# Folding partial sums before the turn, and two rope products side by side, in a decoder step on eight cores

## The chip, the cores and the metric

The kernel runs on all 8 cores of one Trainium2 chip, the same program on each, with its own slice of the tokens. TensorE (PE) multiplies, VectorE (DVE) and ScalarE (ACT) move and scale what it leaves in PSUM, GpSimd (POOL) starts small transfers and does some elementwise work, and SyncE (SP) starts the large weight transfers. The metric is the device time of one execution, in microseconds, on the slowest core.

## The reference

One step of a hybrid decoder layer for 512 prompt tokens and 8 sequences of 4 sampled tokens, width 2048, all in float32. What bears on the change is the low-rank query, the scores and the query of the memory attention:

```python
z = h @ w_in                                            # h = RMSNorm(x)
q = (rms_norm(z[..., :512], q_norm_g) @ w_q_up).reshape(B, S, 8, 128 + 64)
q_abs = jnp.einsum('bshd,rhd->bshr', q[..., :128], w_uk)   # against the 256 latent numbers of a key
q_pe = apply_rope(q[..., 128:], pos)                       # against its 64 rope numbers
s = (jnp.einsum('bqhr,bkr->bhqk', qa, kv_c)
     + jnp.einsum('bqhd,bkd->bhqk', qp, k_pe)).astype(jnp.float32) * MLA_SCALE
...
q = (h @ w_mem_q).reshape(B, S, MEM_HEADS, MEM_HD)          # memory attention, 4 heads of 128
s = jnp.einsum('bshd,bmhd->bhsm', q, mk).astype(jnp.float32) * (MEM_HD ** -0.5)
```

Ahead of them stand the norms, behind them softmax, values, a spatial gating branch (u and v), the output projection, the memory attention and a squared-ReLU MLP of width 8192.

## The kernel before, in words

Each core works on 64 prompt tokens and 4 sampled ones, the sampled ones repeated to fill 32 rows, so that three groups (`GR`) of 32 rows (`TW`) stand for its tokens. All weights come as a stream of 188 loads of mostly 1 MB (`STREAM` gives the order by name and count), which SP starts in that order into a fixed ring of slots in SBUF (`raw`). A load without a fresh slot waits until PE has multiplied the load that was in the slot before; PE counts these in the semaphore `used`. SP does this in line: what waits holds up all that stand behind it. PE waits for a load's landing in `weights`.

With only 32 rows per group a product would use a quarter of the array's columns. So `k_parts` and `whole` give four products of 32 columns to the four column quarters, "a quad": each takes another piece of the contraction (`k_parts`) or of the output (`whole`). After `k_parts` the four quarters of PSUM hold partial sums of the same 32 rows, in four bands of 32 partitions, which have yet to be added. `FOLD` is a constant matrix of four stacked 32x32 identities that adds them.

PE's program is written out by hand. Small products that other engines have to follow up are laid between weight loads, so that a load covers the follow-up. The names for these, in the order of the program: `v_load(i)` (one of 8 loads of v, 128-row products with a few quads behind), `turn_parts` (the place where the low-rank query is folded and turned from rows to columns), the `qup` loads (`w_q_up`), the turning of keys (`kv_t`) and of queries (`qh_t`), `qabs`, `prompt_scores(g)` for four groups of 128 score rows, `past_turn` and `past_scores` for the paged cache, `u_load(i)`, `mem_load` (memory keys and values, 128-row products) and `turn_parts` again for the memory query.

`prompt_scores(g)` adds three products in one PSUM bank: two over 128 latent rows (line L1175) and one over 64 rope rows (L1176), which fills half of the array's rows. Rope rows of keys (`KRT`) and queries (`QPP`) lie in partitions 0 to 63.

A `u_load` writes PSUM banks that v's sums were in, so `u_load(0)` waits on `v_gelu`, two ACT instructions that read them. On ACT these stand behind the four exponentials of the scores, each of which waits for a maximum from DVE:

```python
for g in range(4):
    act.wait_ge(s_bias, g + 1)
    signal(run(PR[:, g, :], PR[:, g, :], ACT.Exp, bias=st("nb", g), scale=MLA_SCALE, accum_out=st("sum", g)), s_exp)
act.wait_ge(used, until("v"))
for j in range(2):
    signal(run(V[:, NBLK * j:NBLK * j + NBLK], PSUM[:, V_BANK[j], :], ACT.Gelu_apprx_tanh, scale=st("rx")), v_gelu)
```

## Time and profile before

| what | value |
|---|---|
| three timed runs | 666.3, 691.48, 712.27 us; median 691.48 us |
| the profiled execution | 667.9 us |
| its span on the slowest core (core 0), first to last instruction | 666.3 us |
| spans of the eight cores | 659.9 to 666.3 us |
| outside the span | 1.6 us |
| bytes moved by one core | 211.84 MB |

The rows quoted below are of core 0 of this profiled execution, in microseconds from its span's start. The chip records one float32 product as two instructions, so a count of x8 in a row of the trace is four products of the program. DMA share is the mean busy share of the core's 16 DMA engines.

### The profile page before, as it was taken

The page shows a single profiled execution, that of the slowest core. Times are in us where ns is not written, and L with a number is a line of the kernel's source. Part 1 is how long each engine was busy: PE and PEld are TensorE (multiplying, and loading weights), DVE is VectorE, ACT ScalarE, POOL GpSimd, SP SyncE. Part 2 cuts the span into 40 slices and gives each one's busy share as a digit, 9 for nine tenths or more (in the row PEclk, how much of TensorE's full clock was granted, in tenths as well). Part 3 has the DMA queues.
Part 4 walks back from the last instruction along what each step waited for, and adds up shares of the span by engine and source line. Part 5 has one row for each costly group of instructions (what it writes and reads, how often), then busy time and mean ns, then how long its engine had stood idle before and what let it go on. Part 6 is the DMA issues. An engine that isn't in the chain of part 4 may idle for free.

```text
span 666.3 us, 11553 instructions; the slowest of 8 cores (659.9 to 666.3 us)
## 1 busy us (share of the span) xinstructions
PE 644.2 (97%) x5426; PEld 250.1 (38%) x5426; DVE 94.2 (14%) x167; ACT 82.2 (12%) x161; POOL 24.9 (4%) x36
## 2 busy tenths in 40 slices
PE   5999999999999999999999999999999999999985
PEld 3663554465343435443233333333333333222221
DVE  1952122323115210022000000000000000000002
ACT  2302112432103100122002011010010000000001
POOL 0002201000004000000000000000000000000000
PEclk9999899999999999999999999999999999999998
DMA  8999999869999999979999999999999999999992
GB/s 256 328 329 283 316 324 338 284 209 290 321 321 335 339 341 346 335 263 292 335 342 340 342 341 322 346 333 345 340 333 331 335 343 341 336 334 342 341 338 108
DMA packets 33567, 211.84 MB, mean 318 GB/s; under 512 B 3676, under 2 KB 7776, under 8 KB 9584
## 3 DMA queue, kind: packets, MB, share of 16 engines
q1 hardware_dynamic: 31456, 199.77, 89.2%
q0 software_dynamic: 1824, 11.17, 5.1%
q8 instruction: 42, 0.69, 0.4%
q10 hardware_dynamic: 240, 0.17, 0.1%
q14 instruction: 5, 0.04, 0.0%
HBM read 209.96 MB, written 1.14 MB: 317 GB/s over the span
## 4 chain that ended last, share of the span: by engine, by line
PE 85%; DMA 12%; DVE 1%; SPq 1%; ACT 0%; issue 0%; DVEq 0%
PE psum L1071 46%; DMA weights_raw<-in_w_stream 10%; PE psum L1061 8%; PE psum L1001 5%; PE psum L1034 5%; PE psum L1014 3%; PE psum L1049 2%; PE psum L1421 2%; PE psum L1080 2%; DMA x_blocks<-in_x_blocks 1%; PE psum L1038 1%; PE psum L1126 1%; PE psum L1175 1%; PE psum L1262 1%; PE psum L1197 1%; PE psum L1022 1%
## 5 line engine op out<-in xcount | busy, mean ns | idle before, releaser
L1071 PE MATMUL psum<-weights_raw,acts_packed_t 128*32 128x512 f32 x696 | 79.0, 593 | 0.0
L1071 PE MATMUL psum<-weights_raw_after,acts_packed_t 128*32 128x512 f32 x648 | 72.9, 593 | 0.0
L1071 PE MATMUL psum<-weights_raw,hidden_t 128*32 128x512 f32 x600 | 68.0, 593 | 2.1 <-DMA weights_raw<-in_w_stream 2.0
L1071 PE MATMUL psum<-weights_raw_after,hidden_t 128*32 128x512 f32 x504 | 57.2, 593 | 2.8 <-DMA weights_raw_after<-in_w_stream 2.7
L926 DVE TENSOR_TENSOR x_rows<-x_rows,psum 128x512 f32<-128x512 f32 x6 | 4.1, 688 | 349.6 <-PE psum L1071 341.3
L1071 PEld LDWEIGHTS psum<-weights_raw,acts_packed_t 128*32 128x32 f32 x696 | 21.9, 110 | 48.9 <-issue 48.9
L1071 PEld LDWEIGHTS psum<-weights_raw_after,acts_packed_t 128*32 128x32 f32 x648 | 20.5, 110 | 46.8 <-issue 46.8
L1071 PEld LDWEIGHTS psum<-weights_raw,hidden_t 128*32 128x32 f32 x600 | 18.6, 110 | 48.1 <-issue 39.9
L1071 PEld LDWEIGHTS psum<-weights_raw_after,hidden_t 128*32 128x32 f32 x504 | 15.6, 110 | 41.9 <-issue 33.0
L1001 PE MATMUL psum<-weights_raw,x_sets_scaled 128*128 128x320 f32 x96 | 26.9, 434 | 1.7 <-DVE x_sets_scaled L730 1.7
L504 ACT ACTIVATE square_junk<-x_rows 128x512 bf16<-128x512 f32 x9 | 5.7, 630 | 181.4 <-DVE x_rows L926 173.3
L690 ACT ACTIVATE hidden_rows<-psum,row_stats 128x512 f32<-128x512 f32 x12 | 7.4, 685 | 127.4 <-PE psum L1071 127.4
L1071 PE MATMUL psum<-weights_raw_more,acts_packed_t 128*32 128x512 f32 x192 | 21.9, 593 | 0.0
L1001 PEld LDWEIGHTS psum<-weights_raw,x_sets_scaled 128*128 128x128 f32 x96 | 18.1, 190 | 9.6 <-DVE x_sets_scaled L730 2.3
L1061 PE MATMUL psum<-weights_raw_after,mem_scaled 128*128 128x512 f32 x48 | 21.4, 598 | 0.0
L1034 PE MATMUL psum<-weights_raw,x_chunk_scaled 128*128 128x512 f32 x40 | 20.2, 652 | 0.0
L1001 PE MATMUL psum<-weights_raw,x_chunk_scaled 128*128 128x320 f32 x32 | 11.6, 514 | 6.0 <-DVE x_chunk_scaled L726 6.0
L1071 PE MATMUL psum<-weights_raw_mem,hidden_t 128*32 128x512 f32 x144 | 16.6, 593 | 0.4 <-DMA weights_raw_mem<-in_w_stream 0.4
L1071 PE MATMUL psum<-weights_raw_more,hidden_t 128*32 128x512 f32 x144 | 16.6, 593 | 0.0
L1071 PE MATMUL psum<-weights_raw_mem,acts_packed_t 128*32 128x512 f32 x144 | 16.6, 593 | 0.0
L486 POOL TENSOR_TENSOR y_rows<-x_rows,final_gain_rows 128x512 f32<-128x512 f32 x1 | 1.3, 1269 | 348.5 <-DVE x_rows L926 348.5
L1061 PE MATMUL psum<-weights_raw,mem_scaled 128*128 128x512 f32 x32 | 14.1, 595 | 0.0
(310 smaller groups left out, 585.6 us busy)
## 6 DMA issues: line engine op xcount, KB each, us to landing
weights_raw<-in_w_stream SPq DMA_DIRECT2D x75, 1024.0 KB, 24.0
weights_raw_after<-in_w_stream SPq DMA_DIRECT2D x55, 1024.0 KB, 24.9
weights_raw_more<-in_w_stream SPq DMA_DIRECT2D x22, 1024.0 KB, 21.7
weights_raw_mem<-in_w_stream SPq DMA_DIRECT2D x12, 1024.0 KB, 25.6
weights_raw_mixer<-in_w_stream SPq DMA_DIRECT2D x7, 1024.0 KB, 27.3
weights_raw_sums<-in_w_stream SPq DMA_DIRECT2D x7, 1024.0 KB, 23.8
x_blocks<-in_x_blocks SPq DMA_DIRECT2D x3, 1024.0 KB, 13.4
weights_raw<-in_w_qup SPq DMA_DIRECT2D x4, 768.0 KB, 11.8
```

Of the source, the lines that this page charges most:

```text
L690: signal(run(HR[:, g, :], PSUM[:, UP_BANK[i % 2][g], :], ACT.Relu, scale=st("x3", g)), hr_out)
L1001: mm(PSUM[:, KV_BANK[m], 0:KVW], XO[:, m - 1, k, :] if m else XC[:, k, :], w[:, q, 0:KVW], start=k == 0, stop=k == KD - 1)
L1014: out = mm(PSUM[TW * j:TW * j + TW, banks[g], :], acts(TILES * i + j, g), w[:, j, :], start=first, stop=last)
L1022: last = mm(PSUM[:, bank, at:at + TW], t[:, g, P * c:P * c + P], FOLD[:, 0:TW], start=True, stop=True)
L1034: mm(PSUM[:, V_BANK[j], :], XC[:, k, :], w[:, 2 * q + j, :], start=k == 0, stop=k == KD - 1)
L1038: last = mm(PSUM[TW * j:TW * j + TW, VS_BANK, 0:VSW], XS[:, k, :], w[:, 2 * q + j // 2, VSW * (j % 2):VSW * (j % 2) + VSW], start=k == 0, ...
L1049: last = mm(PSUM[TW * j:TW * j + TW, U_BANK[g], 0:VSW], own(k, g), w[:, 2 * q + j // 2, VSW * (j % 2):VSW * (j % 2) + VSW], start=k == 0, ...
L1061: last = mm(PSUM[:, banks[mb], :], MEMX[:, k, P * mb:P * mb + P], w[:, q, :], start=k == 0, stop=k == KD - 1)
L1071: out = mm(PSUM[TW * j:TW * j + TW, banks[g], :], t[:, k, TW * g:TW * g + TW], w[:, j, :], start=first, stop=last)
L1080: last = tp(PSUM[:, bank, P * m:P * m + P], src[:, P * m:P * m + P], ident)
L1126: last = mm(PSUM[TW * j:TW * j + TW, QUP_BANK[g], 0:2 * QW], QT[:, k, TW * g:TW * g + TW], w[:, j, 0:2 * QW], start=k == 0, stop=k == QUP_ ...
L1421: out = mm(PSUM[TW * j:TW * j + TW, bank, :], t[:, k, TW * g:TW * g + TW], w[:, j, :], start=first, stop=last)
```

## The change

Three things are changed, and the order of PE's program with them.

The low-rank query: instead of twelve products of 128x32 that fold and turn at once (`turn_parts`), one quad adds the partial sums (`fold_parts`: `FOLD` is now the stationary side, 512 columns stream through, and the four column quarters take the three groups and the first once more), DVE copies the result out of PSUM (`ZQF`), and four 128x128 transposes turn it (`turn_folded`). Between the two PE steps stands `v_load(1)`, and behind the second `v_load(2)`, which stood behind the `qup` loads before. The gains are applied by one DVE instruction where there were three.

The memory query likewise: `fold_parts`, `mem_load("mv", 1)`, `turn_folded`, with a DVE copy (`QMF`) between.

The rope rows: keys and queries are copied out of PSUM to partitions 0 to 63 or 64 to 127 (the keys to both, the odd score groups' queries to the upper half), and `prompt_scores` takes two groups: first their four latent products, then their two rope products, one in each half of the array's rows and each into its group's own PSUM bank. The later v loads move up by one place, and none stands between the two pairs of score groups any more.

```diff
-STREAM = (("kv", 4), ("q", 4), ("v", 2), ("qup", 4), ("v", 6), ("u", 8), ("out_c", 8), ("out_a", 8), ("mk", 2), ("mq", 4),
+STREAM = (("kv", 4), ("q", 4), ("v", 3), ("qup", 4), ("v", 5), ("u", 8), ("out_c", 8), ("out_a", 8), ("mk", 2), ("mq", 4),
...
-        KRT = region("rope_t", [ROPE, SEQ + TW], 20992)
+        KRT = region("rope_t", [P, SEQ + TW], 20992)
+        ZQF = region("q_low_rows", [P, NBLK], 68608)
-        QPP = region("q_rope_prompt", [ROPE, HEADS * QP], 27264)
+        QPP = region("q_rope_prompt", [P, HEADS * QP], 27264)
+        QMF = region("mem_q_rows", [P, NBLK], 103744)
...
-            act.wait_ge(qm_t, 1)
-            signal(nc.scalar.copy(QMT[:, :, :].rearrange("p j (g t) -> p j g t", g=GR), grouped(QMT_BANK)), qmt_out)
+            act.wait_ge(qm_t, 2)
+            signal(nc.scalar.copy(QMT[:, :, :], tiles(QMT_BANK, w=P)[:, :, 0:RW]), qmt_out)
...
             dve.wait_ge(zq_t, 1)
-            for g in range(GR):
-                signal(tt(QT[:, :, TW * g:TW * g + TW], tiles(ZQ_T_BANK, at=P * g), wide(G[:, GAINS["q"]:GAINS["q"] + 4], 4, TW),
-                          ALU.mult), qt_out)
+            signal(copy(ZQF[:, :], PSUM[:, ZQ_F_BANK, :]), zq_out)
+            dve.wait_ge(zq_t, 2)
+            signal(tt(QT[:, :, :], tiles(ZQ_T_BANK, w=P)[:, :, 0:RW], wide(G[:, GAINS["q"]:GAINS["q"] + 4], 4, RW), ALU.mult), qt_out)
...
             dve.wait_ge(kv_t, 1)
-            signal(copy(KRT[:, 0:SEQ], PSUM[0:ROPE, KVT_BANK[2], :]), kv_t_dve)
+            for at in (0, ROPE):
+                signal(copy(KRT[at:at + ROPE, 0:SEQ], PSUM[0:ROPE, KVT_BANK[2], :]), kv_t_dve)
...
-                signal(copy(heads(QPP[:, :].rearrange("p (h t) -> p h t", h=HEADS), m, 2), t[:, :, 0:2, :]), qp_out)
+                for odd, at in enumerate((0, ROPE)):
+                    signal(copy(heads(QPP[at:at + ROPE, :].rearrange("p (h t) -> p h t", h=HEADS), m, 2)[:, odd:4:2, :, :],
+                                t[:, odd:4:2, 0:2, :]), qp_out)
...
+            dve.wait_ge(qm_t, 1)
+            signal(copy(QMF[:, :], PSUM[:, QMF_BANK, :]), qm_out)
...
-            def turn_parts(t, bank, s):
-                for g in range(GR):
-                    for c in range(4):
-                        at = P * g + TW * c
-                        last = mm(PSUM[:, bank, at:at + TW], t[:, g, P * c:P * c + P], FOLD[:, 0:TW], start=True, stop=True)
+            def fold_parts(t, bank, s):
+                for tile in range(TILES):
+                    last = mm(PSUM[TW * tile:TW * tile + TW, bank, :], FOLD[:, 0:TW], t[:, tile % GR, :], start=True, stop=True)
+                last.then_inc(s, 1)
+            def turn_folded(t, bank, s):
+                for c in range(4):
+                    last = tp(PSUM[:, bank, P * c:P * c + P], t[:, P * c:P * c + P], ident)
                 last.then_inc(s, 1)
...
-            turn_parts(ZQP, ZQ_T_BANK, zq_t)
+            fold_parts(ZQP, ZQ_F_BANK, zq_t)
             v_load(1)
+            pe.wait_ge(zq_out, GR + 1)
+            turn_folded(ZQF, ZQ_T_BANK, zq_t)
+            v_load(2)
             pe.wait_ge(zq_sum, 1)
...
-            def prompt_scores(g):
-                w = slice(P * g, P * g + P)
-                out = PSUM[:, SCORE_BANK[g], :]
-                for r in range(RT):
-                    mm(out, QAP[:, r, w], KT[:, r, 0:SEQ], start=r == 0, stop=False)
-                mm(out, QPP[:, w], KRT[:, 0:SEQ], start=False, stop=True).then_inc(scored, 1)
+            def prompt_scores(*groups):
+                for g in groups:
+                    for r in range(RT):
+                        mm(PSUM[:, SCORE_BANK[g], :], QAP[:, r, P * g:P * g + P], KT[:, r, 0:SEQ], start=r == 0, stop=False)
+                for g, at in zip(groups, (0, ROPE)):
+                    mm(PSUM[:, SCORE_BANK[g], :], QPP[at:at + ROPE, P * g:P * g + P], KRT[at:at + ROPE, 0:SEQ],
+                       start=False, stop=True).then_inc(scored, 1)
...
-            prompt_scores(0)
-            prompt_scores(1)
-            v_load(6)
-            prompt_scores(2)
-            prompt_scores(3)
+            prompt_scores(0, 1)
+            prompt_scores(2, 3)
             v_load(7)
...
             pe.wait_ge(rooted, ROOTED["m"])
-            turn_parts(QMP, QMT_BANK, qm_t)
+            fold_parts(QMP, QMF_BANK, qm_t)
             mem_load("mv", 1, MV_BANK)
+            pe.wait_ge(qm_out, GR + 1)
+            turn_folded(QMF, QMT_BANK, qm_t)
```

On PE, from the first v load to the `qup` loads, the program before (`q_low_parts` are the partial sums, `x_chunk_scaled` and `x_samples` the operands of a v load, `q_low_t` that of `qup`):

```order
L1034 MATMUL psum<-weights_raw_more,x_chunk_scaled 128x512 x4
L1038 MATMUL psum<-weights_raw_more,x_samples 32x256 x8
L1022 MATMUL psum<-consts_sb,q_low_parts 128x32 x12
L1034 MATMUL psum<-weights_raw,x_chunk_scaled 128x512 x4
L1038 MATMUL psum<-weights_raw,x_samples 32x256 x8
L1117 MATMUL psum<-consts_sb,q_low_square_sums 32x2 x12
L1126 MATMUL psum<-weights_raw,q_low_t 32x384 x48
```

The same stretch of the changed program (`q_low_rows` is what DVE copies out):

```order
L1046 MATMUL psum<-weights_raw_more,x_chunk_scaled 128x512 x4
L1050 MATMUL psum<-weights_raw_more,x_samples 32x256 x8
L1028 MATMUL psum<-q_low_parts,consts_sb 32x512 x4
L1046 MATMUL psum<-weights_raw,x_chunk_scaled 128x512 x4
L1050 MATMUL psum<-weights_raw,x_samples 32x256 x8
L1034 MATMUL psum<-consts_sb,q_low_rows 128x128 x4
L1046 MATMUL psum<-weights_raw,x_chunk_scaled 128x512 x4
L1050 MATMUL psum<-weights_raw,x_samples 32x256 x8
L1132 MATMUL psum<-consts_sb,q_low_square_sums 32x2 x12
L1141 MATMUL psum<-weights_raw,q_low_t 32x384 x48
```

The twelve small products have become a quad and four transposes, with one v load between these and one more ahead of the sums of squares.

On PE at the prompt scores, the program before (`q_abs_prompt` with `latent_t` are the latent products, `q_rope_prompt` with `rope_t` the rope products):

```order
L1175 MATMUL psum<-latent_t,q_abs_prompt 128x512 x2
L1176 MATMUL psum<-rope_t,q_rope_prompt 128x512
L1175 MATMUL psum<-latent_t,q_abs_prompt 128x512 x2
L1176 MATMUL psum<-rope_t,q_rope_prompt 128x512
L1034 MATMUL psum<-weights_raw,x_chunk_scaled 128x512 x4
L1038 MATMUL psum<-weights_raw,x_samples 32x256 x8
L1175 MATMUL psum<-latent_t,q_abs_prompt 128x512 x2
L1176 MATMUL psum<-rope_t,q_rope_prompt 128x512
L1175 MATMUL psum<-latent_t,q_abs_prompt 128x512 x2
L1176 MATMUL psum<-rope_t,q_rope_prompt 128x512
```

And the changed program there, from the v load ahead of the scores to the one behind them:

```order
L1046 MATMUL psum<-weights_raw,x_chunk_scaled 128x512 x4
L1050 MATMUL psum<-weights_raw,x_samples 32x256 x8
L1197 MATMUL psum<-latent_t,q_abs_sample 32x4 x2
L1197 MATMUL psum<-rope_t,q_rope_sample 32x4
L1190 MATMUL psum<-latent_t,q_abs_prompt 128x512 x4
L1193 MATMUL psum<-rope_t,q_rope_prompt 128x512 x2
L1190 MATMUL psum<-latent_t,q_abs_prompt 128x512 x4
L1193 MATMUL psum<-rope_t,q_rope_prompt 128x512 x2
L1046 MATMUL psum<-weights_raw,x_chunk_scaled 128x512 x4
L1050 MATMUL psum<-weights_raw,x_samples 32x256 x8
```

The v load between the second and the third score group has gone ahead of the scores, and the rope products stand in pairs.

## Rows read from the trace of the kernel before

**Rows 1.** The page: DMA's mean busy share in 40 slices, in tenths.

```profile
DMA  8999999869999999979999999999999999999992
```

**Rows 2.** Chain that ended last, its end: start, us, what.

```profile
613.69 34.92 DMA weights_raw<-in_w_stream
648.65 10.55 PE psum L1071 x96
```

**Rows 3.** Engine PE's waits from 60 to 590 us, the largest: total, times, longest.

```profile
PE psum L1208 <- DVE past_t L824: 0.5, 1, 0.5
```

**Rows 4.** Stages: length, busy us by engine (instructions), then granted clock, DMA share, GB/s.

```profile
60.00:120.00 60.00, 60.00 (x398) 30.21 (x395) 12.10 (x35) 7.92 (x18) 8.49 (x13) 0.97 1.00 326
120.00:180.00 60.00, 59.42 (x730) 32.48 (x733) 19.11 (x52) 19.73 (x43) 0.56 (x1) 1.00 0.81 269
180.00:285.00 105.00, 105.00 (x705) 44.44 (x702) 19.54 (x27) 13.82 (x25) 9.06 (x7) 1.00 1.00 336
285.00:305.00 20.00, 19.64 (x149) 8.78 (x151) 4.33 (x12) 3.45 (x11) 0.00 (x0) 1.00 0.74 261
305.00:590.00 285.00, 285.00 (x2618) 87.49 (x2614) 4.20 (x7) 18.26 (x32) 0.59 (x1) 1.00 1.00 336
65.00:75.00 10.00, 10.00 (x86) 5.91 (x89) 1.67 (x5) 0.76 (x2) 0.10 (x1) 0.83 0.99 332
```

**Rows 5.** The DMA queue's own waits: total, times, longest.

```profile
SPq L402 <- PE psum L1071: 255.4, 107, 7.1
...
SPq L373 <- DMA out_mv<-mem_v_rows: 7.1, 1, 7.1
```

**Rows 6.** The same chain around the two turns and in the MLP.

```profile
49.20 5.15 PE psum L1014 x48
...
65.01 2.79 PE psum L1022 x24
...
254.70 2.60 PE psum L1022 x24
...
404.57 2.71 PE psum L1071 x24
407.28 0.59 PE psum L1080 x4
407.87 36.19 PE psum L1071 x336
```

**Rows 7.** The same chain at the prompt scores and behind them.

```profile
110.28 1.91 PE psum L1175 x4
112.19 1.05 PE psum L1176 x2
...
123.81 3.63 PE psum L1034 x8
127.44 1.00 PE psum L1038 x16
128.44 1.46 PE psum L1197 x12
```

**Rows 8.** DVE behind the fourth score group, timeline: start, us, instruction.

```profile
123.85 0.69 DVE L817 TENSOR_TENSOR probs<-psum,consts_sb 128x512 f32<-128x512 f32 x1 [1.37 <-PE psum L1176]
...
125.30 0.15 DVE L819 TENSOR_SCALAR row_stats<-row_stats 128x1 f32<-128x1 f32 x1
```

**Rows 9.** ACT behind the fourth score group, timeline.

```profile
125.48 0.72 ACT L564 ACTIVATE probs<-probs,row_stats 128x512 f32<-128x512 f32 x1 [2.15 <-DVE row_stats L819]
...
126.32 1.28 ACT L569 ACT_TABLE_LOAD   x1
128.51 1.27 ACT L569 ACTIVATE v_rows<-psum,row_stats 128x512 f32<-128x512 f32 x2 [0.91 <-PE psum L1038]
```

**Rows 10.** DVE behind the key turn, timeline.

```profile
88.38 0.68 DVE L791 COPY rope_t<-psum 64x512 f32<-64x512 f32 x1 [2.81 <-PE psum L1141]
```

**Rows 11.** DMA issues from 40 to 120 us: KB, median us to landing.

```profile
out_kv<-latent_rows POOLq DMA_DIRECT2D x1, 80.0 KB, 16.2
```

More of the change, by code:

```diff
@@ L346, in trunk @@
         V_BANK, VS_BANK, VS_FOLD_BANK = (0, 1), 2, 2
-        ZQ_T_BANK, Q_STAT_BANK, QUP_BANK = 3, 7, (4, 5, 6)
+        ZQ_F_BANK, ZQ_T_BANK, Q_STAT_BANK, QUP_BANK = 6, 3, 7, (4, 5, 6)
         KVT_BANK, QN_BANK, QR_BANK, QABS_BANK = (3, 4, 5, 7), (6, 3), (4, 5), ((7, 6), (3, 4))
@@ L355, in trunk @@
         MK_BANK, MV_BANK, X2_BANK, X2_FOLD_BANK = (6, 7), (0, 1), (2, 3, 1), 5
-        MQ_BANK, MKT_BANK, QMT_BANK = (4, 2, 3), (2, 3), 5
+        MQ_BANK, MKT_BANK, QMF_BANK, QMT_BANK = (4, 2, 3), (2, 3), 4, 5
         MS_BANK, PMT_BANK, OM_BANK, MO_BANK = (6, 7), (2, 3), (4, 2), (5, 6, 7)
@@ L532, in _ @@
             root(st("kv", n=SETS), st("kv", n=SETS), KV)
-            act.wait_ge(qt_out, GR)
-            signal(run(ZSQ[:, :, :].rearrange("p c (g t) -> p g c t", g=GR),
-                       PSUM[:, ZQ_T_BANK, 0:GR * P].rearrange("p (g c t) -> p g c t", g=GR, c=4), ACT.Square), zq_sq)
+            act.wait_ge(qt_out, 1)
+            signal(run(ZSQ[:, :, :], tiles(ZQ_T_BANK, w=P)[:, :, 0:RW], ACT.Square), zq_sq)
             act.wait_ge(q_stat, 1)
@@ L790, in _ @@
             dve.wait_ge(kv_t, 1)
-            signal(copy(KRT[:, 0:SEQ], PSUM[0:ROPE, KVT_BANK[2], :]), kv_t_dve)
+            for at in (0, ROPE):
+                signal(copy(KRT[at:at + ROPE, 0:SEQ], PSUM[0:ROPE, KVT_BANK[2], :]), kv_t_dve)
             for r in range(RT):
                 signal(copy(KT[:, r, SEQ:SEQ + TW], PSUM[:, KVT_BANK[3], TW * r:TW * r + TW]), kv_t_dve)
-            signal(copy(KRT[:, SEQ:SEQ + TW], PSUM[0:ROPE, KVT_BANK[3], TW * RT:TW * RT + TW]), kv_t_dve)
+            signal(copy(KRT[0:ROPE, SEQ:SEQ + TW], PSUM[0:ROPE, KVT_BANK[3], TW * RT:TW * RT + TW]), kv_t_dve)
             dve.wait_ge(qh_t, 1)
@@ L1120, in _ @@
             pe.wait_ge(kv_out, SETS)
-            pe.wait_ge(qt_out, GR)
+            pe.wait_ge(qt_out, 1)
             for k in range(QUP_LOADS):
@@ L1128, in _ @@
                 last.then_inc(used, 1)
-            v_load(2)
+            v_load(3)
             pe.wait_ge(kv_ready, SETS)
@@ L1143, in _ @@
             last.then_inc(kv_t, 1)
-            v_load(3)
+            v_load(4)
             pe.wait_ge(q_roped, 2)
             pe.wait_ge(kv_t_act, RT)
-            pe.wait_ge(kv_t_dve, 4)
+            pe.wait_ge(kv_t_dve, 5)
             for m in range(2):
@@ L1155, in _ @@
             last.then_inc(qh_t, 1)
-            v_load(4)
+            v_load(5)
             pe.wait_ge(qn_out, 2)
-            pe.wait_ge(qp_out, 4)
+            pe.wait_ge(qp_out, 6)
             pe.wait_ge(ld_uk, 16)
@@ L1165, in _ @@
                 last.then_inc(qabs, 1)
-            v_load(5)
+            v_load(6)
             pe.wait_ge(qa_act, 4)
             pe.wait_ge(qa_dve, 4)
-            def prompt_scores(g):
-                w = slice(P * g, P * g + P)
-                out = PSUM[:, SCORE_BANK[g], :]
-                for r in range(RT):
-                    mm(out, QAP[:, r, w], KT[:, r, 0:SEQ], start=r == 0, stop=False)
-                mm(out, QPP[:, w], KRT[:, 0:SEQ], start=False, stop=True).then_inc(scored, 1)
+            def prompt_scores(*groups):
[5 more added lines that the diff above has]
+                       start=False, stop=True).then_inc(scored, 1)
             for part in range(RT + 1):
                 last = mm(PSUM[0:S32, NEW_BANK, 0:TS], QAS[:, part, :] if part < RT else QPS[:, :],
-                          KT[:, part, SEQ:SEQ + TS] if part < RT else KRT[:, SEQ:SEQ + TS], start=part == 0, stop=part == RT)
+                          KT[:, part, SEQ:SEQ + TS] if part < RT else KRT[0:ROPE, SEQ:SEQ + TS], start=part == 0, stop=part == RT)
             last.then_inc(sn, 1)
-            prompt_scores(0)
-            prompt_scores(1)
-            v_load(6)
-            prompt_scores(2)
-            prompt_scores(3)
+            prompt_scores(0, 1)
+            prompt_scores(2, 3)
             v_load(7)
```

## The prediction, made blind

> **What bounds the kernel now.** I read the end of the chain of waits first. A load of weights that was issued at 613.69 us lands 34.92 us later, at 648.61, and PE starts on it at 648.65; what follows is 10.55 us of products and the final norm [rows 2]. So the last loads are used the moment they land: the end hangs on the stream of weights. That alone would make any saving on PE worthless. The page's DMA line says otherwise: the share dips in slices 8, 9 and 18 of 40 [rows 1]. By stages it is 1.00 from 60 to 120 us, 0.81 from 120 to 180, 1.00 from 180 to 285, 0.74 from 285 to 305 and 1.00 from there to 590 [rows 4]. The missing shares are 0.19 x 60 = 11.4 us and 0.26 x 20 = 5.2 us in which the stream stood still. It stood for PE: what the queue that starts the loads waits for is products, 255.4 us in 107 pieces for L1071 alone, that is for slots to come free [rows 5] (most of that is harmless, since at a share of 1.00 earlier loads are still under way). And PE in its turn is busy without a break: from 60 to 180 us 119.42 of 120 us, from 180 to 285 all of it, from 305 to 590 all of it [rows 4], and its largest wait between 60 and 590 is 0.5 us, for DVE, so it never waits for weights there [rows 3].
>
> So there are two regimes. Up to 305 us PE is late, loads lie ready, the slots are full and the stream pauses until PE frees one. From 305 us the stream never pauses and needs a fixed time for what is left. The end is therefore the moment at which the stream stops pausing (305 us) plus a constant, and that moment is set by PE. Every microsecond that PE saves before about 290 us ends the pauses a microsecond sooner, as long as there is pause left to give up: 11.4 us for what is saved before 180 us, 5.2 us more for what is saved between. All three edits lie there.
>
> **The change part by part.** *The low-rank query.* Before, the twelve small products cost 2.79 us here and 2.60 us in the memory attention [rows 6], each 128x32 with a 128-column operand to be loaded; for this one I take the middle, 2.70. Now a quad of 512 columns: six of them take 5.15 us, 0.86 each. And four 128x128 transposes: 0.59 us [rows 6]. That is 1.45 us, and 1.25 us saved (1.15 to 1.34 by the two readings). What is added is off PE: DVE copies 128x512 out of PSUM, and like the 0.69 us of the same shape [rows 8] this lies under `v_load(1)`, which is 3.63 + 1.00 = 4.63 us on PE [rows 7]. Gains, squares and sums of squares follow the transposes under `v_load(2)`, as they followed the twelve products under `v_load(1)`. Were that cover gone, the copy would cost its 0.7 us and no more.
>
> *The memory query.* 2.60 us against the same 1.45. Its neighbours are 128-column products, so the quad brings a change of shape in and out. Its price: three quads behind the transposes take 2.71 us, three in the run behind them 36.19 / 14 = 2.59 [rows 6], so 0.13 us. I take 1.0 us saved (0.9 to 1.15). The copies on DVE and ACT lie under memory loads of eight products of 128x512, at 3.63 / 4 = 0.91 us each [rows 7] 7.3 us a load.
>
> *The rope products.* A group of scores takes 1.91 us for two latent products and 1.05 us for one rope product [rows 7], four groups 11.84 us. Now a pair takes four latent products, the shape of a v load's first four, 3.63 us [rows 7], and two rope products in different halves of the rows. No row of the trace shows two products in two halves of the rows at once. Bounds from the nearest rows: if they run together, a pair's two cost one, 1.05 us; if one after the other, the second adds half of 1.91, 0.96 us. A pair is then 4.68 or 5.64 us, four groups 9.36 or 11.28, the saving 2.48 or 0.56 us. A loss is excluded, since the same products are done with fewer changes of shape. I take 2.48, because the quads show the like in the other direction: four products in four quarters of the columns take 0.86 us [rows 6], while one such product over the whole width takes 3.63 / 4 = 0.91 [rows 7]; halves of the rows lie nearer to that than to a queue.
>
> [...]
>
> *What the halves cost elsewhere.* DVE copies the keys' rope rows twice, 0.68 us more [rows 10], and the queries' in four pieces instead of two. Both lie under a v load of 4.63 us that PE does in between; the later step would have to wait only if DVE's work there grew past that, and then by the excess.
>
> *The v load that is gone from between the pairs* is a term of its own. It gave DVE and ACT time for the first two groups' softmax. Now the last two groups are ready together, and PE needs 4.63 us for `v_load(7)` and 1.46 us for `past_turn(0)` [rows 7], together 6.1 us, before `u_load(0)`, which waits for the two v activations on ACT. What stands ahead of these on ACT and DVE, counted from the last score group: two groups on DVE at 1.60 us each (123.85 to 125.45) [rows 8], the last exponential 0.84 us (125.48 to 126.32), a table load of 1.28 us, and the activations' own 1.27 us [rows 9]: 3.20 + 0.04 + 0.03 + 0.84 + 1.28 + 1.27 = 6.66 us. Before it was one group, and ACT even stood 0.91 us waiting for PE [rows 9]. So PE waits some 0.6 us for ACT there, where it didn't (0 if the rope products run one after the other, since the third group is then early; up to 0.7). Behind it on PE is everything, so it counts in full.
>
> The order of the loads changes by one v load ahead of four `qup` loads. With PE not waiting for weights between 60 and 590 us [rows 3] that moves nothing, and each load still waits for the same one to leave its slot.
>
> Sum: 1.25 + 1.0 + 2.48 - 0.6 = 4.1 us. Of it 3.1 us are saved before 130 us and can come out of the 11.4 us of pause, 1.0 us out of the 5.2. Against the profiled execution's 667.9 us (span 666.3 and 1.6 outside) this gives **663.8 us**. The three timed runs have their median at 691.48, 23.6 above the profiled one, and no row of the profile says what took that; 666.3 us, the lowest, is 1.6 below it.
>
> **The rivals.** *The rope halves queue up.* Then 1.25 + 1.0 + 0.56 - 0 = 2.8 us and 665.1 us. For it: half the rows did not make a rope product cheaper, 1.05 us against 0.96 for a latent one. Against it: the quads.
>
> *The stream has a pace of its own.* If the pauses at 120 to 180 and 285 to 305 us are made up anyhow, for instance because all cores' transfers share one memory and run slower where none pauses, the saving stays on PE as more loads lying ready: 667.9 us. For it: with the share at 1.00 the rate is 326 GB/s in one stage and 336 in two others [rows 4], so it isn't a constant. Against it: 0.81 and 0.74 go with 269 and 261 GB/s, so pauses do cost bytes.
>
> *Slower: the store that holds the queue.* At the end of the second pause the queue of weights waits 7.1 us for the store of memory values (out_mv) before it may reuse their place [rows 5], with all later loads behind it. The store lands fast because the engines are half idle then; in a full stretch a store of 80 KB took 16.2 us [rows 11]. If the stream comes to that point with no pause left, the store takes 9.1 us longer and the loads behind it start that much later: 667.9 - 4.1 + 9.1 = 672.9 us. It turns the sign from 7.1 + 4.1 = 11.2 us of landing on. Against it: PE, which releases the store, is to gain more (4.1 us) than the loads before it (3.1).
>
> [...]
>
> **How the numbers follow.** 0.53 for the forecast (its own range 662.5 to 665), 0.13 for the lower clock gone as well, 0.13 for the halves in a queue, 0.16 for the stream's own pace, 0.05 for the store. All but the store lie between 662 and 668; with the 0.3% by which executions differ the lower end is 660. At the upper end a median of runs as spread as those shown would be 691.48 - 4.1 = 687.4, and I can't tell from the profile how the next ones will lie, so the range goes to 689 to hold it and the store as well. Two per cent, about what a measurement of this kernel can tell from no change, is 13.4 us, and no case reaches it against a like execution: 0.06 faster, 0.91 within, 0.03 slower, the odd ones for the spread of the runs.
>
> **What would show it.** In the profile of the changed kernel: a quad and four transposes of 0.86 and 0.59 us at both places; two rope products whose starts are some nanoseconds apart, and pairs of 4.7 us; a wait of PE for ACT at the first u load of some 0.6 us; the DMA share from 120 to 180 us up by 3 us' worth and from 285 to 305 by 1; the end of the second pause 4 us sooner, at some 301 us. It is wrong if the pauses end no sooner, if a rope pair takes 5.6 us, or if another wait has come up on PE before 300 us.

## The result, and the profile after

| what | before | changed |
|---|---|---|
| runs | 10: 666.3 to 712.27 us | 10: 661.01 to 787.85 us |
| median of all of them | 691.7 us | 688.43 us |
| the undisturbed ones | 666.3, 666.3, 667.02, 667.26 us | 661.01, 661.37, 662.28, 662.38 us |
| ratio of these, with its 95% interval | | 0.9926 (0.9908 to 0.9943) |
| profiled execution, and its span on the slowest core | 667.9, 666.3 us | 661.31, 659.7 us |
| mean span of its eight cores | 662.5 us | 656.7 us |

The change makes the kernel faster by 0.74% (0.57 to 0.92), 4.9 us of 666.7. In the other six runs of the changed kernel some cores were granted 0.95 of the clock or less and took 25 us and more longer; six of the kernel before took 691 us and more, and these set both medians.

The rows are of core 6, the slowest one now, unless another is named. The page's DMA line has the same dips as [rows 1], shallower: slice 8 is 9 where it was 8, slice 9 is 6 as before, slice 18 is 8 where it was 7 (and slice 19 is 8, not 9, since the slices are shorter):

```profile
DMA  8999999969999999988999999999999999999992
```

The chain of waits (start, us, what) at the two folds and at the score pairs, against [rows 6, 7]:

```profile
65.60 0.86 PE psum L1028 x8
...
71.09 0.59 PE psum L1034 x4
...
109.42 3.63 PE psum L1190 x8
113.05 1.06 PE psum L1193 x4
114.11 3.63 PE psum L1190 x8
117.74 1.11 PE psum L1193 x4
...
250.29 1.00 PE psum L1028 x8
...
258.35 0.44 PE psum L1034 x4
```

A quad and four transposes take 0.86 + 0.59 = 1.45 us at the low-rank query and 1.00 + 0.44 = 1.44 us at the memory query, where twelve products took 2.79 and 2.60. The two rope products of a pair take 1.06 and 1.11 us together, as long as one did; in the trace they start 7 ns apart (112.977 and 112.984 us).

PE's waits from 60 to 590 us (total, times, longest), against [rows 3], all of them now:

```profile
PE psum L1061 <- ACT v_rows L571: 0.5, 1, 0.5
PE psum L1223 <- DVE past_t L829: 0.5, 1, 0.5
PE psum L1427 <- DVE mem_v_rows L965: 0.4, 1, 0.4
```

The first is new: it is the one of the first u load for the v activations. The second is that of [rows 3]; the third was there before too (L1410, 0.4 us).

The stages, as [rows 4]:

```profile
60.00:120.00 60.00, 60.00 (x404) 28.90 (x397) 15.60 (x41) 7.93 (x18) 8.51 (x13) 1.00 1.00 333
120.00:180.00 60.00, 58.90 (x756) 32.31 (x758) 18.64 (x53) 20.18 (x43) 0.56 (x1) 1.00 0.89 286
180.00:285.00 105.00, 105.00 (x690) 43.04 (x683) 22.01 (x34) 14.84 (x30) 9.07 (x7) 1.00 1.00 337
285.00:305.00 20.00, 19.64 (x161) 8.28 (x162) 5.13 (x9) 4.03 (x11) 0.59 (x1) 1.00 0.77 260
305.00:590.00 285.00, 285.00 (x2626) 87.27 (x2622) 0.87 (x2) 16.20 (x28) 0.00 (x0) 1.00 1.00 338
```

Since the cores differ, the pauses are better read as means of all eight: the share from 120 to 180 us rose from 0.816 to 0.872, that from 285 to 305 from 0.780 to 0.851. That is 3.4 us of pause less in the first stretch and 1.4 in the second, 4.8 us together.

The saving on PE itself is read from where its steps start. On core 1, the kernel before (timeline: start, us, instruction), first the fold, the first u load, the memory fold and the memory values:

```profile
65.19 2.87 PE L1022 MATMUL psum<-consts_sb,q_low_parts 128*128 128x32 f32 x24
...
128.39 1.07 PE L1049 MATMUL psum<-weights_raw,x_chunk_scaled 128*32 128x256 f32 x16
...
253.08 2.76 PE L1022 MATMUL psum<-consts_sb,mem_q_parts 128*128 128x32 f32 x24
...
294.36 1.97 PE L1410 MATMUL psum<-mem_probs_t,mem_v_rows 128*128 128x64 f32 x16 [0.36 <-DVE mem_v_rows L958]
```

The same places on core 1 of the changed kernel:

```profile
63.30 1.04 PE L1028 MATMUL psum<-q_low_parts,consts_sb 128*32 128x512 f32 x8
...
123.30 1.07 PE L1061 MATMUL psum<-weights_raw,x_chunk_scaled 128*32 128x256 f32 x16 [0.53 <-ACT v_rows L571]
...
248.09 1.06 PE L1028 MATMUL psum<-mem_q_parts,consts_sb 128*32 128x512 f32 x8
...
288.23 1.97 PE L1427 MATMUL psum<-mem_probs_t,mem_v_rows 128*128 128x64 f32 x16 [0.36 <-DVE mem_v_rows L965]
```

From the fold to the first u load: 63.20 us before, 60.00 now. From one fold to the other: 187.89 and 184.79. From the memory fold to the memory values: 41.28 and 40.14. So PE saved 3.1 to 3.2 us at the low-rank query and the scores, the new wait included, and 1.14 at the memory query, 4.24 in all. The other cores show the same to 0.03 us, but for core 0 of the kernel before, whose first piece is 64.89 us: that is the lower-clock piece of [rows 4], 1.69 us.

The store of the memory values holds the queue as long as before (7.1 us in [rows 5]):

```profile
SPq L376 <- DMA out_mv<-mem_v_rows: 7.4, 1, 7.4
```

And the end of the chain is again a load used as it lands, with 10.71 us of products behind it, as in [rows 2] (behind 590 us PE does wait for weights, 5.3 us in all on this core, 3.4 to 5.5 us on the eight):

```profile
607.57 34.30 DMA weights_raw<-in_w_stream
641.87 0.04 issue
641.91 10.71 PE psum L1083 x96
```

### The profile page after: what moved, and what is told of

The parts are those of the page before. It is cut to its first block, busy times and chain, and to the rows that moved or that the text cites. A ratio compares the mean times of both kernels' runs of the same rounds, so it can differ in the third digit from the quotient of the medians.

```text
span 659.7 us, 11508 instructions; the slowest of 8 cores (653.9 to 659.7 us)
## 1 busy us (share of the span) xinstructions
PE 637.4 (97%) x5402; PEld 244.6 (37%) x5402; DVE 96.6 (15%) x170; ACT 82.3 (12%) x161; POOL 25.0 (4%) x36
## 3 DMA queue, kind: packets, MB, share of 16 engines
HBM read 209.96 MB, written 1.14 MB: 320 GB/s over the span
## 4 chain that ended last, share of the span: by engine, by line
PE 85%; DMA 11%; DVE 2%; ACT 1%; issue 0%; SPq 0%; DVEq 0%
PE psum L1083 47%; PE psum L1073 8%; PE psum L1008 6%; DMA weights_raw<-in_w_stream 5%; DMA weights_raw_sums<-in_w_stream 5%; PE psum L1046 4%; PE psum L1021 3%; PE psum L1061 2%; PE psum L1438 2%; PE psum L1092 2%; PE psum L1141 1%; DMA weights_raw<-in_w_kv 1%; PE psum L1190 1%; PE psum L1277 1%; PE psum L1050 1%; PE psum L1212 1%
## 5 line engine op out<-in xcount | busy, mean ns | idle before, releaser
L1046 PE MATMUL psum<-weights_raw,x_chunk_scaled 128*128 128x512 f32 x40 | 18.3, 601 | 0.0
```

The source lines that it names most:

```text
L1046: mm(PSUM[:, V_BANK[j], :], XC[:, k, :], w[:, 2 * q + j, :], start=k == 0, stop=k == KD - 1)
```

## The experiments

My theory for these runs: PE's time counts in full up to the end of the last pause of the stream, and behind it not, since loads lie ready there; two products in different halves of the rows run together; the new wait comes from the v load that is gone from between the pairs. The rival to the first: PE bounds the kernel everywhere, so that any microsecond counts, and the pauses are only its shadow. The rival to the second: the two rope products queue, and the pairs gain by something else.

The later runs fell on other chips, where most cores were granted 0.89 to 0.95 of the clock, often several values within one execution. So beside the ratios the spans are compared by the granted clock. The table has the mean span of pairs of neighbouring cores (0 and 1, 2 and 3 and so on), in us, over all executions of a kernel on that chip, with the number of such pairs, for the clocks and chips that the text draws on; A to E are the chips of the later runs. Single pairs spread: of the changed kernel on the first chip 45 pairs had the full clock, 657.3 us in the mean and 655.6 to 659.4 singly, so a mean of one to four pairs is good to a microsecond or so.

| clock, chip | before | changed | early_quads | memory_quads | late_quads |
|---|---|---|---|---|---|
| 1.00, D | 660.5 (3) | | 664.7 (3) | 663.5 (4) | 658.2 (4) |
| 1.00, B | 660.4 (1) | 656.4 (2) | | | 658.5 (3) |
| 0.95, D | 686.3 (14) | | 690.8 (11) | 690.3 (10) | 685.2 (10) |
| 0.95, B | 685.6 (10) | 680.5 (4) | | | 685.1 (6) |
| 0.95, C | 686.0 (6) | 680.0 (4) | 686.9 (3) | | 687.5 (3) |
| 0.91, C | 711.8 (32) | 705.4 (27) | 713.8 (15) | | 713.4 (15) |
| 0.91, E | 712.3 (49) | 706.8 (14) | | | 713.7 (35) |
| 0.91, B | 711.3 (23) | 705.2 (20) | | | 713.1 (15) |
| 0.89, A | 729.5 (14) | | 733.4 (12) | 732.9 (12) | 733.3 (12) |

**Where does PE's time count?** Three kernels, each the changed one with nine quads added that change no result, 9 x 0.86 = 7.7 us of PE: the fold at the low-rank query nine times more (early; the last argument of `fold_parts` is the number of repeats), the one at the memory query nine times more (memory), and nine quads with a load of the second MLP block ahead of its proper use, at 345 us where the clock is full (late). In this order:

```diff
-            fold_parts(ZQP, ZQ_F_BANK, zq_t)
+            fold_parts(ZQP, ZQ_F_BANK, zq_t, 9)
...
-            fold_parts(QMP, QMF_BANK, qm_t)
+            fold_parts(QMP, QMF_BANK, qm_t, 9)
...
+                    if i == 1 and k == 0:
+                        w = weights(AT["up"][KD])
+                        for _ in range(3):
+                            for g in range(GR):
+                                for j in range(TILES):
+                                    mm(PSUM[TW * j:TW * j + TW, UP_BANK[1][g], :], XT[:, 0, TW * g:TW * g + TW], w[:, j, :],
+                                       start=True, stop=True)
```

On chip A:

> The changed kernel with the fold quad of the low-rank query repeated nine times more (same result each time), 9 x 0.86 = 7.7 us of products on PE at 66 us. Theory (PE sets where the pauses of the weight stream end): the whole 7.7 us reaches the end, 661.8 + 7.7 = 669.5 us, ratio to the kernel before 1.004, and the DMA share from 120 to 180 us falls by about 7.7 us' worth. Rival (the stream has its own pace and makes up pauses): 662 us, ratio 0.993, PE later at 130 us but not at the end.

> The changed kernel with the fold quad of the memory query repeated nine times more, 7.7 us on PE at 250 us, between the two pauses. Theory: the second pause ends 7.7 us later, 669.5 us, ratio 1.004; the share from 120 to 180 us stays, that from 285 to 305 falls. Rival (only what lies ahead of the first pause counts, since the stream runs without a break behind it): 662 us, ratio 0.993.

> The changed kernel with the first load of the second block of up products multiplied three times more ahead of the real one, 9 quads, 7.7 us on PE at some 355 us, behind the last pause. Theory: nothing at the end, 661.8 us, ratio 0.993, since weights lie ready 40 us ahead there and PE meets the stream only near 590 us; PE meets it some 8 us earlier along the way. Rival (PE at 97 per cent busy is the bound everywhere): 669.5 us, ratio 1.004.

Measured: 736.96, 736.3 and 738.07 us beside 734.25 of the kernel before. Nearly all cores had 0.89 or 0.91 of the clock, and there late quads cost as much as early ones. By itself this would speak for the rival.

On chip D:

> The kernel of early_quads again, since all cores of that chip were granted 0.89 of the clock or thereabouts: 7.7 us more on PE at 66 us. Theory at the full clock: 669.5 us, ratio to the kernel before 1.004, DMA share from 120 to 180 us lower than in the changed kernel. Rival (the stream makes up pauses): ratio 0.993.

> The kernel of memory_quads again, for the same reason: 7.7 us more on PE at 250 us. Theory at the full clock: ratio 1.004, the share from 285 us on falls and that from 120 to 180 us stays. Rival (only what lies ahead of the first pause counts): ratio 0.993.

> The kernel of late_quads again, for the same reason: 7.7 us more on PE at some 355 us. Theory at the full clock: nothing at the end, ratio 0.993, PE meets the stream some 8 us later than it does in the changed kernel and waits that much less. Rival (PE is the bound everywhere): ratio 1.004.

Measured: 717.16, 715.53 and 716.54 us beside 714.57, no difference in the slowest cores, which had 0.91. But here some cores had the full clock (first row of the table): 664.7 with early quads, 663.5 with those at the memory query, 658.2 with late ones. At 0.95 it is 690.8, 690.3 and 685.2. So on this chip late quads end 6.5 us ahead of early ones at full clock, and 5.7 us at 0.95.

On chip C, with the changed kernel as base:

> 9 quads more at 66 us, 7.7 us of PE. Theory: 7.7 us more than the changed kernel on the same chip, on cores at the full clock. Rival (the stream makes up pauses): none.

> 9 quads more at some 355 us. Theory: nothing against the changed kernel on cores at the full clock. Rival (PE is the bound everywhere): 7.7 us.

Measured: 717.77 and 717.21 us, ratios to the kernel before 1.0061 (0.9866 to 1.0257) and 1.0005 (0.9976 to 1.0034). At 0.91 both are 8 us above the changed kernel, at 0.95, from three or four pairs each, 6.9 and 7.5 us. No core had the full clock.

On chips E and B, late quads alone:

> 7.7 us more of PE at 355 us, behind the last pause of the stream, against the changed kernel on the same chip. Theory of the two regimes: at full clock 0 to 1 us slower than the changed kernel, since loads lie ready; where the clock granted is near 0.91, some 8 us slower. Rival (PE is the bound everywhere): 7.7 us slower at full clock as well.

> As late_quads_4. Theory of the two regimes: at full clock 0 to 1 us slower than the changed kernel, at 0.91 of it about 8 us slower. Rival (PE is the bound everywhere): about 8 us slower at either clock.

Measured on E: 717.87 us, ratio 0.9996 (0.9968 to 1.0024), nearly all cores at 0.91 and there 6.9 us above the changed kernel. On B 716.51 us. The profiled execution there has cores of all three kinds beside each other, the spans and granted clocks being:

```profile
core 0: 711.6 us, clock 0.914
core 1: 713.8 us, clock 0.913
core 2: 689.3 us, clock 0.953
core 3: 685.3 us, clock 0.954
core 4: 714.3 us, clock 0.914
core 5: 712.1 us, clock 0.912
core 6: 656.7 us, clock 0.998
core 7: 660.9 us, clock 0.997
```

Its stages on core 6 (columns as in [rows 4]):

```profile
120.00:180.00 60.00, 58.90 (x790) 32.63 (x792) 16.76 (x48) 19.36 (x41) 0.56 (x1) 1.00 0.85 284
...
285.00:305.00 20.00, 19.64 (x172) 8.16 (x174) 5.29 (x9) 5.42 (x12) 0.59 (x1) 1.00 0.82 299
305.00:400.00 95.00, 95.00 (x882) 29.11 (x878) 0.54 (x2) 5.75 (x10) 0.00 (x0) 1.00 0.98 330
400.00:500.00 100.00, 100.00 (x914) 30.96 (x910) 0.00 (x0) 9.06 (x15) 0.00 (x0) 1.00 1.00 339
```

And on core 0:

```profile
120.00:180.00 60.00, 60.00 (x601) 32.94 (x604) 17.72 (x45) 18.17 (x37) 1.10 (x2) 0.82 0.63 219
...
305.00:400.00 95.00, 94.73 (x617) 32.90 (x619) 8.56 (x18) 11.14 (x25) 0.59 (x1) 0.83 0.79 273
...
400.00:410.00 10.00, 10.00 (x96) 2.88 (x92) 0.00 (x0) 1.49 (x3) 0.00 (x0) 1.00 0.48 150
410.00:420.00 10.00, 10.00 (x92) 3.31 (x88) 0.00 (x0) 1.59 (x3) 0.00 (x0) 1.00 0.61 210
420.00:430.00 10.00, 10.00 (x100) 3.06 (x96) 0.00 (x0) 0.20 (x1) 0.00 (x0) 1.00 0.84 279
```

The changed kernel without late quads on the same chip (changed_fourth), on core 4, whose mean clock is 0.91 too:

```profile
400.00:410.00 10.00, 10.00 (x92) 3.21 (x88) 0.00 (x0) 3.04 (x5) 0.00 (x0) 1.00 0.92 301
410.00:420.00 10.00, 10.00 (x96) 3.16 (x92) 0.00 (x0) 0.60 (x1) 0.00 (x0) 1.00 0.85 291
```

Core 6 is as the theory has it: hardly a pause behind 305 us, the late quads lie there (from 344.5 us), and pairs of cores like it end 2.1 us above the changed kernel on the same chip (658.5 and 656.4, three pairs and two) for 7.7 us of added work. Core 0 is slowed until nearly 400 us and comes to the same quads only at 399.3 us. Its stream still has a pause to come there: without late quads a core like it stands still for 2.3 us from 400 to 420 us (shares of 0.92 and 0.85), with them core 0 does for 9.1 us, and 1.6 more up to 430. So the quads lie ahead of its last pause, and cores like it end 7.9 us later (713.1 and 705.2). Cores with 0.95 in the mean lie between, 4.6 us on chip B and 7.5 on C: core 2 is slowed until some 365 us and comes to the quads at 377.1 us. One rule fits all three: what counts is whether the work lies ahead of the end of the last pause. The rival falls, at full clock.

My "0 to 1 us" was too low by these pairs, and the chain shows why. With late quads the end of core 6 is PE alone, without a load in it:

```profile
559.83 89.74 PE psum L1083 x836
```

So the slack at the end is worth 7.7 - 2.1 = 5.6 us of PE, and then PE is the bound again. The changed kernel's own profile has a like number: behind 590 us its PE waits 3.4 to 5.5 us for weights, 4.6 us in the mean of the eight cores, and on cores 6 and 7 of late_quads_5 these waits are gone. By them some 3 of the 7.7 us should have come through, so the 2.1 is good to about a microsecond.

Early quads at full clock have no changed kernel beside them on chip D. Against that of chip B, where the kernel before differs by 0.1 us, they cost 8.3 us and those at the memory query 7.1, for 7.7 added; against the first chip's 657.3 us it is 7.3 and 6.2. Within that spread it is the whole price in both.

The pauses show it too. Core 0 of memory_quads_2, at full clock:

```profile
180.00:285.00 105.00, 105.00 (x678) 41.51 (x668) 19.53 (x26) 13.37 (x24) 9.07 (x7) 1.00 0.95 321
285.00:305.00 20.00, 19.64 (x153) 8.91 (x155) 4.60 (x12) 3.44 (x11) 0.00 (x0) 1.00 0.69 248
```

Over its four cores at full clock these shares are 0.96 and 0.63 in the mean, against 1.00 and 0.85 in the changed kernel: 8 us more of pause for 7.7 us of quads. Early quads at 0.81 of the clock in their stretch, on all cores of early_quads_2, take 9.5 us for the nine (ten take 10.50): the share from 60 to 120 us is 0.80 in the mean, that of the changed kernel at 0.81 (changed_fourth) 0.96, 9.5 us more of pause. Two profiled cores had 1.00 there, 4 and 5 of early_quads_3: from 60 to 180 us both have a share of 0.89 where the changed kernel has 0.94 in the mean of its eight, some 5.5 us more of pause for 7.7 added.

**Do the halves run together?** Both rope products of a pair from partitions 0 to 63, all else as changed:

```diff
-                for odd, at in enumerate((0, ROPE)):
-                    signal(copy(heads(QPP[at:at + ROPE, :].rearrange("p (h t) -> p h t", h=HEADS), m, 2)[:, odd:4:2, :, :],
+                for odd in range(2):
+                    signal(copy(heads(QPP[0:ROPE, :].rearrange("p (h t) -> p h t", h=HEADS), m, 2)[:, odd:4:2, :, :],
...
-                for g, at in zip(groups, (0, ROPE)):
+                for g, at in zip(groups, (0, 0)):
```

> The changed kernel with both rope products of a pair taken from partitions 0 to 63, so from the same half of the array's rows; order, counts and copies otherwise as changed. Theory (the halves run together): each pair 0.86 to 0.96 us longer, 5.6 us instead of 4.7, PE's wait for ACT at the first u load gone, so 661.8 + 1.8 - 0.5 = 663.1 us, ratio 0.9945. Rival (what saves is only that two rope products stand side by side, with fewer changes of shape): pairs stay at 4.7 us and 661.8 us, ratio 0.993.

Measured: 728.77 us beside 734.25 before, on chip A (clock 0.89). The time says little without a changed kernel on that chip. The chain on core 5, in a stretch where the granted clock is 1.00 and its latent products take 3.63 us, says it:

```profile
117.95 3.63 PE psum L1190 x8
121.58 1.91 PE psum L1193 x4
123.49 3.63 PE psum L1190 x8
127.12 1.91 PE psum L1193 x4
```

1.91 us for the pair in one half, 1.06 and 1.11 in two: the halves do run together, and this is worth 0.80 to 0.85 us a pair. The rival has a smaller share: two groups took 2 x (1.91 + 1.05) = 5.92 us before [rows 7] and take 3.63 + 1.91 = 5.54 here, so 0.38 us a pair comes from the order alone. Core 5's waits of PE from 60 to 590 us:

```profile
PE psum L1223 <- DVE past_t L829: 0.5, 1, 0.5
PE psum L1427 <- DVE mem_v_rows L965: 0.4, 1, 0.4
```

The wait for ACT is gone, as the prediction said of queued halves: the third group is then early. Cores 0 to 5 all have the clock at 1.00 there (105 to 135 us) and none of them has the wait, while all eight cores of the changed kernel, profiled on the first chip with the clock at 1.00, have it.

**Where does the new wait come from?** The six sample quads of `v_load(6)` stand between the two pairs, to give ACT and DVE time there, and DVE makes the third copy for the paged cache (`past_out(2)`) ahead of the inversion of v:

```diff
+            past_out(2)
...
-            past_out(2)
...
-            v_load(6)
+            v_load(6, (0,))
...
+            v_load(6, (1,))
```

> The changed kernel with the quads of v_load(6) laid between the two pairs of score groups, 1.0 us of products that only move, and DVE's third copy of turned cache rows moved ahead of the v norm. Theory: both waits of PE, 0.5 us for ACT at the first u load and 0.5 us for DVE at the third past_scores, are gone, one or two changes of shape at 0.1 us come in; 661.8 - 0.8 = 661.0 us, ratio 0.9915, the first pause's end 0.8 us sooner. Rival (the waits are cover for something else on ACT that is late next, the copies of cache rows): the waits come back one step later with the same 1 us in total and the ratio stays at 0.993.

Measured on chip D: 708.1 us beside 714.57. Core 2 had the full clock; its waits of PE from 60 to 590 us:

```profile
PE psum L1063 <- ACT v_rows L571: 0.5, 1, 0.5
PE psum L1430 <- DVE mem_v_rows L965: 0.4, 1, 0.4
```

The wait for DVE is gone, that for ACT is not; cores 3, 6 and 7, at 1.00 from 105 to 130 us, show the same. The cover was laid in the wrong place: the wait counts from the last score group, and work between the pairs delays that group by as much as it covers. From the end of the last rope products to the first u load it is 6.57 us on this core (120.12 to 126.69) and 6.57 in the changed kernel (118.85 to 125.42). What the lost wait for DVE is worth is not shown: two pairs at full clock have 655.2 us in the mean, 1.2 less than the changed kernel's two on chip B, and that is within the spread.

> Quads of v_load(6) between the pairs, DVE's third copy of turned rows ahead of the v norm. Theory: 0.8 us less than the changed kernel on the same chip (0.4 to 1.0), ratio to the kernel before some 0.9915. Rival: the waits come back one step later, no gain.

Measured on chip C: 708.85 us, ratio 0.9896 (0.9874 to 0.9917), the same as the changed kernel there (709.07). From 105 to 130 us all its profiled cores had 0.81 of the clock, and none has either wait. The changed kernel on this chip has both waits of 0.5 us on cores 0 and 1, which had 1.00 in that stretch, and neither on the six others, which had 0.81. So there was nothing to gain.

Then the same with `v_load(6, (1,))` behind the second pair:

> The six quads of one v load stand behind the second pair of score groups, as cover for the softmax of the last two groups, and DVE makes a copy for the paged cache ahead of the inversion of v. My theory: both waits of PE of 0.5 us (for ACT at the first u load, for DVE at the paged scores) go, and since they lie ahead of the end of the last pause the kernel is 0.9 us faster than the changed kernel (660.4 against 661.3 at full clock). Rival: the wait for ACT is counted from a chain that moves along with the quads, so it stays near 0.5 us as it did with the quads between the pairs, and the gain is at most 0.5 us.

Measured on chip E: 711.56 us, ratio 0.9882 (0.9850 to 0.9915), against 712.08 of the changed kernel on the same chip. All profiled cores of both had 0.81 from 105 to 130 us and neither wait, so whether this cover takes the wait away at full clock stays open. That the wait goes where the clock of PE is lower, or where a pair takes longer (same_half), does agree with a cover that is too short by half a microsecond.

**Which part gives how much?** The changed kernel again, and one that has the rope pairs but turns both queries by twelve products as before:

```diff
-            fold_parts(ZQP, ZQ_F_BANK, zq_t)
+            turn_parts(ZQP, ZQ_T_BANK, zq_t)
...
-            pe.wait_ge(zq_out, GR + 1)
-            turn_folded(ZQF, ZQ_T_BANK, zq_t)
...
-            fold_parts(QMP, QMF_BANK, qm_t)
+            turn_parts(QMP, QMT_BANK, qm_t)
...
-            pe.wait_ge(qm_out, GR + 1)
-            turn_folded(QMF, QMT_BANK, qm_t)
```

> The changed kernel itself, as the base on the same chip for the three that follow. Ratio to the kernel before 0.993 as first measured; cores at the full clock 654 to 660 us.

> The changed kernel once more, as base for the others on this chip. Theory: 4.9 us faster than the kernel before at full clock (3.8 to 6.1), more (6 to 8 us) where the chip grants some 0.91 of the clock, since there PE is the bound to the end. Rival (the gain belonged to the first chip): no difference.

> The changed kernel, as base for late_quads_5 on the same chip. Theory as for changed_third: 4.9 us under the kernel before where the cores have the full clock, 6 to 8 us under it where they have some 0.91 of it.

> The rope products in pairs, but both queries folded and turned by twelve small products as before. Theory: the twelve products take 2.6 to 2.8 us at each place again, the pairs 4.7 us, and the kernel lies 2.2 us above the changed one at full clock (663.6 against 661.3) and some 2.7 us under the one before. Rival (the gain is all of the folds): the time of the kernel before.

Measured: the changed kernel 709.07 us, ratio 0.9898 (0.9869 to 0.9927) on C; 712.08 us, 0.9884 (0.9851 to 0.9918) on E; 708.46 us, 0.9894 (0.9841 to 0.9947) on B. With the rope pairs alone 714.9 us, 0.9960 (0.9911 to 1.0008). At 0.91 on chip E the mean spans are 712.3 before, 709.9 (18) with the pairs alone and 706.8 with all: 2.4 us for the pairs and 3.1 for the two folds. At this clock the gain of the whole is 5.5 to 6.4 us (chips E, C and B), so the 0.993 that I had expected of the changed kernel on C was the ratio of full clock; at full clock it is 4.0 us on chip B, from one pair of the kernel before and two of the changed one.

## Why the prediction was right in its terms and wrong in its last step

**The step that failed** is the last one, from the saving to the predicted time and its chances. I took the saving off the profiled execution, 667.9 us, and named 663.8 as the time, though I had seen that the median of the runs lay 23.6 us above and had worked out 687.4 for it. The median came out at 688.43, 24.6 us from the number named. What the runs showed in place of that base: six of ten executions of either kernel take 688 us and more and set the medians, 691.7 and 688.43, while the like undisturbed ones go from 666.7 to 661.8. That 687.4 lies within 1.0 us of the median is in part luck, since it hangs on how many executions are of which kind. And I called 2% what a measurement can tell from no change: the interval of the ratio is 0.35% wide, so a change of 0.74% is told from none easily. A forecast of -4.1 us, 0.6%, should have been called a measurable gain by its own sum. The 0.3% by which I let executions differ, for the lower end of the range, was an assumption that no run had shown; the four undisturbed runs lie within 0.14% before and 0.21% after.

**The regimes** held. PE's time ahead of the last pause counts in full, 7.1 and 8.3 us for 7.7 added; behind it 2.1 of 7.7. The rival that the stream keeps a pace of its own falls with the early and memory quads: the pauses grew by 8 us with the memory quads at full clock and by 9.5 us with the early ones at 0.81, where the nine take 9.5, and the end moved with them.

**The terms.** Low-rank query and rope pairs with the new wait: 3.1 us forecast, 3.1 to 3.2 measured. Quad and transposes: 1.45 forecast, 1.45. Rope pair: 4.68 forecast, 4.69 and 4.74, so the rival of queued halves falls. New wait: 0.6 forecast, 0.53. Memory query: 1.0 forecast, 1.14 measured, as the quad and its transposes took 1.44 us there and 0.13 had been allowed for the change of shape. Together 4.24 us where I said 4.1. A pair's two rope products alone: 1.05 us forecast, 1.06 and 1.11 measured, 1.8 and 1.7 times as fast as the 1.91 in one half (same_half).

**Pauses.** 3.1 and 1.0 us less forecast, 3.4 and 1.4 measured over the eight cores. On core 0 the second pause ended at 306 us (a share of 0.49 from 304 to 306) and now ends at 300 (0.62 from 298 to 300); 1.7 of these 6 us are the lower-clock piece, and I had drawn 305 and 301.

**The store** (a rival with 0.05) did not come: 7.4 us of queue where 7.1 stood, in a pause that is still there.

**The lower clock** (0.13 among the chances, for its being gone as well) did come. From 65 to 75 us core 0 had 0.83 of the clock in the kernel before [rows 4], 0.50 in the part from 68 to 70 us, and 1.00 in the changed one. The piece is worth the 1.7 us by which core 0 was longer up to the first u load, so the case stands at 663.8 - 1.7 = 662.1 us, and the undisturbed runs, 661.0 to 662.4, lie nearer to that than to my 663.8. Core 0 was the slowest core of the profiled execution before, at 666.3, and the next one stood at 664.2; less 4.24 that makes 660.0, and the slowest core now has 659.7. So some 2 us of the 6.6 between the two profiled executions are core 0 no longer standing out, and the forecast proper had not counted this gain. Whether the twelve products caused that piece is open: the seven other cores of the same execution had the same products and a clock of 1.00.

**What stays open.** The measured 4.9 us (3.8 to 6.1) lies 0.7 above the 4.24 found on PE, the full-clock pairs on chip B 0.2 below; with one pair of the kernel before and two of the changed one there, I can't say which is nearer. Part of the 0.7 may be core 0's lower-clock piece, if it stood in more executions than the one profiled; no run shows that.

## What to carry to other kernels

Where a stream of loads pauses for want of slots, find the end of its last pause: work ahead of it counted in full here (8.3 and 7.1 us for 7.7 added), work behind it only beyond what lay ready (2.1 of 7.7), and a core slowed to 0.91 in the mean had its last pause elsewhere (up to 420 us, against some 300). Set a saving against the figure that will be measured, and state it as a ratio with the spread of like runs, not with a round two per cent. When a cover between two steps is taken out, count from the last event that the waiting engine needs, since work put ahead of that event covered nothing here (6.57 us from the one to the other, with it and without).

## What the runs showed of the hardware

Two products of 64 rows, 512 columns, from partitions 0 to 63 and 64 to 127 and into two PSUM banks, take 1.06 and 1.11 us together (changed kernel, core 6, L1193 at 113.05 and 117.74 us); both from partitions 0 to 63 they take 1.91 (same_half, core 5, L1193 at 121.58 and 127.12 us). The granted clock is 1.00 in both places.

The granted clock reads 0.50 on core 0 of the kernel before from 68 to 70 us and 1.00 from 74 us to 600 us. On the slowed cores of the later runs it has another reading: it is 0.81 in every piece of 4 us from 20 to 44 us and in every piece of 10 us from 340 to 390 (core 0 of late_quads_5), with PE busy in 4.00 of the 4 us ahead of the fall, at 12 to 16 us. In between it is back at 1.00 from 180 to 230 us, and it returns to 1.00 before 400 us and stays there to 690 us, with PE busy in 10.00 of the 10 us from 380 to 390. Products are longer in proportion: 4.42 us for eight instructions of 128x512 at 0.81 (changed_third, core 2, from 68.27 us), 3.63 us at 1.00 (changed kernel, core 6, from 109.42 us), and 3.63 / 4.42 is 0.82.

This reading goes by pairs of cores: in the execution above cores 0, 1, 4 and 5 have 0.91 in the mean, 2 and 3 have 0.95, and 6 and 7 the full clock. Over the 172 executions with a clock for each core the mean clocks within a pair differ by 0.006 at most, while the two pairs of one die differ by more than 0.02 in 96 of 344 cases. So it does not go by whole dies: cores 4 and 5, on one die with 6 and 7, had 0.91 beside their full clock.

The price of a slower PE in a kernel that is bound by the stream at its end: from 1.00 to 0.91 of the clock in the mean, the span of the kernel before goes from 660.4 to 711.3 us (chip B), 7.7%, with a single pair at full clock. The stages of changed_fourth above show how: the pauses of a slowed core reach to 420 us, where at full clock the last one ends at some 300.
